# First experts from the 8x8 corner of the sums, with return columns, feed-forward output and dots reordered

## The edit

Head 0's first eight experts are searched among the 64 sums of the top eight of each half, since the largest eight of all 256 sums lie there; the second eight of each half are searched afterwards, in `whole_grid`, where the other sums are built and the corner, without the eight taken, is put back. The second eight's experts are made before the last column remainder (`norm4_11`), and the second tile's scale after the first dot. Return columns: their first two jobs move ahead of chunk 11's output, and one quarter of chunk 13 between the jobs. In the feed-forward output the first chunk's quarters go 1, 0, 2, 3, so that the first products write the other pair of banks. `hT` is allocated before `gains_xT`.

```diff
+        hT = [sb("hT_hi", ...), sb("hT_lo", ...)]
         gains_xT = sb("gains_xT", [P, G_COLS + TB * D])
-        hT = [sb("hT_hi", ...), sb("hT_lo", ...)]
...
+                if c == C_ATT - 1:
+                    hi_columns("ret", (0, 1), gain=G_RET)
                 chunk_out(c, c % 2, ...)
-            hi_columns("ret", gain=G_RET)
+            hi_at(13, n=512, quarters=(0,))
+            hi_columns("ret", (2, 3), gain=G_RET)
+            hi_at(13, n=512, quarters=(1, 2, 3))
             nc.scalar.preload_act_table(ACT.Sqrt)
-            hi_at(13, n=512)
...
-            lo_columns("ret", gain=G_RET)
-            lo_at(13, n=512)
+            lo_columns("ret", (0, 1), gain=G_RET)
+            lo_at(13, n=512, quarters=(0,))
+            lo_columns("ret", (2, 3), gain=G_RET)
+            lo_at(13, n=512, quarters=(1, 2, 3))
...
             def first_eight():
-                me.put(V.tensor_copy(tk_ixf[:], tk_ix[:]))
-                me.put(V.tensor_tensor(cand[:]...))                # 256 sums
+                me.put(V.tensor_copy(tk_ixf[:, :, 0:EIGHT], tk_ix[:, :, 0:EIGHT]))
+                me.put(sums(corner, EIGHT))                        # 64 sums
...
-                me.link(V.max_index(pos[:, 0:8], best[0][:, 0:8], cand[:]))
-                experts_of(0, 0, 8)
+                me.link(V.max_index(pos[:, 0:EIGHT], best[0][:, 0:EIGHT], corner))
+                experts_of(0, 0, EIGHT, side=EIGHT)
+
+            def whole_grid():
+                dve.sem_inc(dve_held, 1)
+                me.put(V.match_replace(corner_rest, best[0][:, 0:EIGHT], corner, -3.0e38))
+                both_halves(1)
+                me.settle()
+                me.put(V.tensor_copy(tk_ixf[:, :, EIGHT:TOPK], tk_ix[:, :, EIGHT:TOPK]))
+                me.link(sums(cand[:], TOPK))
+                me.put(V.tensor_copy(cand[:]...[:, 0:EIGHT, 0:EIGHT], corner_rest...))
...
             both_halves(0)
             one_lo_columns("mixed_11", 1, 1)
-            both_halves(1)
             first_eight()
             for q in range(4):
                 query_lo(0, q)
+            whole_grid()
             out2_row(1, 0)
             out2_row(1, 1)
+            second_eight()
             one_lo_columns("norm4_01", 0, 1)
-            second_eight()
+            experts_of(0, 8, TOPK)
             one_lo_columns("norm4_11", 1, 1)
             variance("norm4", 1)
-            experts_of(0, 8, TOPK)
-            peer_scale(1)
...
-                expert_head(n, ...)
+                expert_head(n, ..., then={} if n else {0: lambda: peer_scale(1)})
...
-                for q, b in [...] if last_f else [(q, b) for q in range(4) for b in range(TB)]:
+                quarters = (1, 0, 2, 3) if f == 0 else range(4)
+                if f == 0:
+                    tr_ready(n_ff)
+                for q, b in [...] if last_f else [(q, b) for q in quarters for b in range(TB)]:
...
-                    done(q, b, last)
+                    if f > 0 or q > 1:
+                        done(q, b, last)
+                    elif q == 0 and b == TB - 1:
+                        last.then_inc(w_used, 2)
```

## What the kernel has to compute

```python
# block 1: attention and retention, merged, then a gated feed-forward (ret @ w_ret_o, silu(gate)*up @ w_down)
merged = sigmoid(ga) * (att @ w_att_o) + sigmoid(gr) * (ret @ w_ret_o)
x = x + merged @ w_out
x = x + (silu(h @ w_gate) * (h @ w_up)) @ w_down
# block 2: gMLP and banded attention, then experts; for each block of 128 tokens and each of 8 heads:
q = (xb @ w_query).reshape(128, 8, 2, 128)
sc = einsum('thpd,hpkd->thpk', q, sub_keys)
s_top, i_top = top_k(sc, 16)                       # of 128 keys, for each of 2 halves
cand = s_top[:, :, 0, :, None] + s_top[:, :, 1, None, :]      # 16 x 16 sums
best, pos = top_k(cand.reshape(128, 8, 256), 16)
eidx = take_along_axis(i_top_0 * 128 + i_top_1, pos)          # 16 experts per token and head
g = softmax(best)
h = gelu(einsum('thkd,td->thk', expert_u[eidx], xb))
out = einsum('thk,thkd->td', g * h, expert_v[eidx])
```

## Baseline

| what | value |
|---|---|
| median of 3 runs | 1188.39 us (1187.71 to 1189.77) |
| profiled execution, its own time | 1187.22 us |
| profiled span | 1185.5 us |
| TensorE busy | 1056.2 us (89%) |
| VectorE busy | 809.5 us (68%) |
| DMA bytes | 369.50 MB, mean 312 GB/s |
| gathers, software queue | 273.46 MB, 56.0% of the engines' span |
| granted TensorE clock, mean | 0.986 |

### One profiled run, no edit

One profiled execution on the slowest core, in us unless ns is written; L12 is line 12 of the kernel. 1 busy time (PEld: TensorE's weight loads), 2 busy tenths in 40 slices (PEclk: granted clock), 3 DMA queues, 4 the chain that ended last, 5 costly groups with the idle time before them and its releaser, 6 DMA issues.

```text
span 1185.5 us, 13282 instructions
## 1 busy us (share of the span) xinstructions
PE 1056.2 (89%) x3820; PEld 662.6 (56%) x3820; DVE 809.5 (68%) x1695; ACT 612.8 (52%) x1347; POOL 319.0 (27%) x283
## 2 busy tenths in 40 slices
PE   8999999999999999997999998878777777877777
PEld 7788878888887877884545444423222222332232
DVE  5663656755545587878697787766776677667755
ACT  7464554454444466926564655445444444543453
POOL 1000000100000000013454544454545444554451
PEclk9999999999999999998999999998999999999999
DMA  8463337955534655569999999999999999999997
GB/s 321 144 208 110 125 124 236 321 179 177 177 117 154 223 189 204 178 213 389 386 420 422 421 421 422 421 422 421 420 422 421 421 419 422 414 423 421 423 422 292
DMA packets 95761, 369.50 MB, mean 312 GB/s; under 512 B 6544, under 2 KB 30104, under 8 KB 63072
## 3 DMA queue, kind: packets, MB, share of 16 engines
q0 software_dynamic: 38464, 273.46, 56.0%
q1 hardware_dynamic: 57248, 95.45, 23.8%
HBM read 367.82 MB, written 1.06 MB: 311 GB/s over the span
## 4 chain that ended last, share of the span: by engine, by line
PE 49%; DMA 20%; DVE 15%; issue 7%; POOL 4%; ACT 3%; SPq 1%; POOLq 0%; DVEq 0%; ACTq 0%
DMA uv_ring<-in_peer_uv,expert 19%; PE gemm L1682 12%; PE gemm L1684 12%; PE gemm L1683 12%; PE gemm L2092 8%; DVE uv_ring L1570 5%; POOL uv_ring L479 4%; PE trb L1676 2%; PE mmb L1764 1%; DVE hit L1519 1%; DVE hit L1517 1%; DVE picked L1520 1%; DMA x_sb<-in_x 1%; ACT diag L934 1%; DVE w_both L976 1%
## 5 line engine op out<-in xcount | busy, mean ns | idle before, releaser
L2092 PE MATMUL gemm<-uv_ring,diag 128*128 128x512 f32 x1020 | 488.3, 620 | 113.0 <-ACT diag L934 112.8
L479 POOL DMA_INDIRECT uv_ring<-in_peer_uv,expert x256 | 307.8, 1202 | 398.4 <-PE gemm L2092 269.4
L1570 DVE CUSTOM_DVE_ANT_0 uv_ring<-uv_ring,gains_xT 128x1024 f32<-128x1024 f32 x256 | 309.1, 1222 | 139.3 <-DMA uv_ring<-in_peer_uv,expert 139.2
L2092 PEld LDWEIGHTS gemm<-uv_ring,diag 128*128 128x128 f32 x1020 | 188.0, 195 | 385.7 <-ACT diag L934 211.7
L976 DVE TENSOR_TENSOR w_both<-raw,w_both 128x1024 fp32r<-128x1024 f32 (+1 forms) x184 | 193.1, 1061 | 153.0 <-ACT w_both L532 152.3
L532 ACT ACTIVATE w_both<-raw 128x1024 fp32r<-128x1024 f32 (+1 forms) x184 | 168.7, 927 | 184.2 <-PE gemm L1684 182.1
L1683 PE MATMUL gemm<-w_both,hT_hi 128*128 128x512 f32 (+1 forms) x592 | 230.1, 389 | 0.0
L1682 PE MATMUL gemm<-w_both,hT_hi 128*128 128x512 f32 (+1 forms) x544 | 218.4, 401 | 5.3 <-DVE w_both L976 5.1
L928 ACT ACTIVATE hid_g<-hid,scales 128x1 f32<-128x1 f32 x256 | 74.9, 293 | 282.0 <-DVE hid L1570 280.0
L1684 PE MATMUL gemm<-w_both,hT_lo 128*128 128x512 f32 (+1 forms) x544 | 211.3, 388 | 0.0
L1683 PEld LDWEIGHTS gemm<-w_both,hT_hi 128*128 128x128 f32 x592 | 112.0, 189 | 28.3 <-issue 7.0
(11 more groups left out here) (277 smaller groups left out, 902.1 us busy)
## 6 DMA issues: line engine op xcount, KB each, us to landing
raw<-in_w_in SPq DMA_DIRECT2D x30, 1024.0 KB, 5.0
raw<-in_w_gate SPq DMA_DIRECT2D x22, 512.0 KB, 3.7
raw<-in_w_up SPq DMA_DIRECT2D x22, 512.0 KB, 4.7
raw<-in_w_down SPq DMA_DIRECT2D x22, 512.0 KB, 3.2
raw<-in_w_out SPq DMA_DIRECT2D x8, 1024.0 KB, 4.9
uv_ring<-in_peer_uv,expert POOLq DMA_INDIRECT x258, 13.3
raw<-in_w_ret_o SPq DMA_DIRECT2D x4, 1024.0 KB, 5.1
raw<-in_peer_w_query SPq DMA_DIRECT2D x4, 1024.0 KB, 5.1
```

The source lines that it names most:

```text
L479: nc.gpsimd.indirect_dma_start(out=uv_ring[k % RING][:, 0:width], out_offset=None, in_=peer_uv, in_offset=bass.IndirectOffsetOnAxis(ap=exp ...
L1570: V.tensor_tensor_reduce(out=u_row, in0=u_row, in1=xn[:, b, :], scale=1.0, scalar=0.0, op0=ALU.mult, op1=ALU.add, accum_out=hid[par][:, k: ...
L2092: last = nc.tensor.matmul(gemm[2 * b + n][:], diag[k % 4][:], uv_ring[k % RING][:, D + n * CHUNK:D + (n + 1) * CHUNK], start=(begin and k ...
```

## Forecast, written ahead of the run

The prediction took the expert stage as bound by its transfers and TensorE as setting the time before the gathers; 2.0 + 1.4 + 2.3 = 5.7 us off 1188.4 gave 1182.7 us, range 1179.5 to 1186.3 us.

## Timing with the edit

New time over old: 0.9895, so faster.

The changed kernel takes 1176.14 us (median of 4 runs, 1174.76 to 1176.79) against 1188.05 us before (4 runs): 11.9 us less, a ratio of 0.9895 with a 95% interval of 0.9879 to 0.9910. The forecast was 1182.7 us, with 1179.5 us as its lower bound: the direction was right, half of the gain was not seen.

What follows compares the result with a forecast made beforehand.

Steps and rivals of the forecast that it cites:

- The step that failed: Allocating `hT` before `gains_xT`: the moved buffer should change nothing; no time was given for it.
- That the end moves with the gathers' start: Expert stage, 593 to 1175 us: DMA engines busy throughout at 421 GB/s, so the end follows the moment the gathers begin.
- Return columns and feed-forward quarters: Two TensorE waits before the gathers: reordering saves about 2 us on weight remainders, the quarter going first 1.4 us.
- The first term: TensorE, 150 to 440 us: of 2.7 us waiting for weight remainders about 2 us go, with small column-buffer waits beside.
- First experts: Head 0's search: second search off the path 1.3 us, smaller operations 1.0 us; gather 0 starts 2.3 us sooner.
- The two early gathers: Start of the gathers: the two that may start at once keep the DMA busy until the third may go.
- the forecast's strongest argument for a slower kernel: Other experts made early delay TensorE's product and gathers 6 onward; chunk 11's later output eats the first saving: 1189.0 us; slower 0.03.
- The three terms that were priced: Savings before the gathers: weight remainders 2.0 us, last feed-forward bank 1.4 us, first experts 2.3 us; sum 5.7 us.

## Afterwards

### Why the prediction missed, point by point

The main cause: about half of the gain, 5.7 of 11.9 us, comes from the line that moves the buffer `hT`. Moved alone in the kernel before, it brought 1188.76 to 1181.54 us (ratio 0.9946); the full change with `hT` put back to its old start (modulo 512 bytes) took 1181.88 us instead of 1176.14. The matmuls that load their stationary operand from `hT` follow each other at 227.8 ns instead of 232.3 on average, also where their order is unchanged; some 1,470 of them stand ahead of the gathers. What counts is the start of `hT` relative to that of the streamed weights: with the buffer of the weights moved by 128 bytes and `hT` left at its old start modulo 512, the step was 227.9 ns.

**The step that failed** is the sentence that the moved buffer should change nothing; the runs showed 5.7 us in its place (7.2 us with the buffer alone moved). It was set down without a price, as the diff changes no size and no instruction there, and no row of the profile of before looks like a wait: TensorE shows 100% busy in that stretch, at a granted clock of 1.00, the 2.4 GHz level, before and after. Yet that profile had the sign of it: the same shape of matmul kept 232 ns on `hT` and 227 ns on `ffT`. The latter on TensorE's timeline of the kernel before, ten steps in 2.27 us:

```profile
379.88 0.39 PE L1682 MATMUL gemm<-w_both,ffT_hi 128*128 128x512 f32 x1
...
382.15 0.39 PE L1683 MATMUL gemm<-w_both,ffT_hi 128*128 128x512 f32 x1
```

A comparison of the start-to-start times of equal matmuls on different buffers would have shown a cost of 5 ns each; what ended it could be learned only by a run. The page "SBUF — State Buffer" of the Trainium skill, section "Who interferes with whom", gives TensorE two independent read ports, one for the moving operand and one for the weight load, and says that TensorE never waits on anyone; as far as that would make the place of an operand free of cost, the measurement decides otherwise, since 128 bytes of shift made 232 ns of 227.

**That the end moves with the gathers' start** held within a microsecond or two. The transfers run at 420 to 421 GB/s in both kernels; in the profiled executions gather 0 starts 11.5 us earlier (528.30 to 516.76 us) and the end comes 10.6 us earlier, in the medians 11.9 us.

**Return columns and feed-forward quarters**, forecast as 2.0 + 1.4 us, measured 3.5 us at gather 2 with the buffer's old start. The wait for weight remainders behind the return columns (1.1 us) went, so did the two waits for column buffers (0.9 us), and the 1.5 us for the last feed-forward bank. The first term was thus made of two parts of about equal size, where the forecast had counted about 2 us as weight remainders and the column buffers as small waits beside them. By TensorE's lead behind each stage the return columns brought 2.5 us and the quarters 1.1 us: the quarters won the wait of 1.5 us and lost some 0.4 us again in the product behind it, for a reason that stays open. That the two add up as forecast is in part luck.

**First experts**, forecast as 2.3 us: the sequence became 2.3 us shorter (5.8 to 3.5 us), and an operation over 64 elements takes 0.22 us, as estimated. Gather 0 gained 1.9 us of this. With the old search and order of dots put back the kernel took 1178.95 us, 2.8 us more. The way to the end was only in part the one described: gathers 2 to 7 wait for TensorE products and gained nothing. The two early gathers did not keep the DMA busy until the third could go, as the forecast had it: from 518.5 to 521.5 us it moved some 203 GB/s, half of the later rate. Gather 6 even came 0.4 us later, the way of the forecast's strongest argument for a slower kernel (the other experts, made early, delay the product that gather 6 waits for); the cause of these 0.4 us was not tested apart. But the dots began 3.1 us sooner, which the forecast named beside the start, and with them gather 8 came 4.0 us sooner.

The three terms that were priced add up to 5.7 us forecast, and the full change with the old start of the buffer was faster by 0.54% (ratio 0.9946), some 6.4 us. The range missed because a changed line stood in the sum at nothing; the sizes that were off in the counted terms are a few tenths of a microsecond each.

### What to carry to other kernels

A line that only moves a buffer can be worth as much as the reordering beside it: when one feeds a long stream of matmuls, look at the start-to-start time of equal matmuls on different buffers, not at busy shares or waits, which show nothing here. In this kernel the starts of the stationary and the moving operand should differ by a multiple of 256 bytes within the partition; a small buffer of 128 bytes placed ahead was enough to win 6.0 us (1188.18 to 1182.23 us in the kernel before) or to lose 5.7 us (in the changed one). Shorten a search for its effect on the first consumer that frees a buffer, not only on the first issue.

### What the runs showed of the hardware

For back-to-back pairs of weight load and matmul (128 by 128 weights, 512 columns, float32r) ahead of the gathers, at a granted clock of 1.00 in the stretches looked at:

| stationary, start modulo 512 | moving, start modulo 512 | difference | mean step |
|---|---|---|---|
| `hT` 256 (before; also the changed kernel with a buffer of 128 bytes ahead) | 128 | 128 | 232.3 and 232.5 ns |
| `hT` 128 (the changed kernel; moved alone; 384 bytes ahead) | 128 | 0 | 227.8 ns |
| `hT` 384 (128 bytes ahead, in the kernel before) | 128 | 256 | 227.9 ns |
| `hT` 256, with `w_both` moved by 128 bytes | 256 | 0 | 227.9 ns |
| the same `hT` 256, streaming `out_hi` and `out_lo` | 128 | 128 | 233.2 ns |
| `ffT` 128, with `w_both` moved by 128 bytes | 256 | 128 | 232.4 ns |
| `ffT` 128 (before) | 128 | 0 | 226.9 ns |

In every pairing of this table a difference of 0 or 256 bytes gives the fast step and one of 128 either way the slow one. Why it is so is not shown, and smaller shifts than 128 bytes were not tried. In the expert stage, where products on `hT` come six matmuls at a time between the rows, the steps from one product on `query_hi` to the next average 230 to 232 ns in every kernel run here, whatever the starts: the table holds for the long streams ahead of the gathers only.

The page "TensorE: Matmul & The Clock Gate" of the Trainium skill, section "Back-to-back issue gap", gives N/2.4 + 2.5 ns for an isolated matmul at the full clock, which for 512 columns would be 215.8 ns, an estimate; the steps here, each with its weight load, are 11 ns above it at their best.

A side effect of the earlier dots lies in the clock. With the old search TensorE idled 4.58 us ahead of the first expert row, and the stretch from there was granted 0.55, near the 1.2 GHz level; with the new search it idled 1.46 us and kept 1.00, the 2.4 GHz level. The two stretches, old search first, each with the line of TensorE's timeline for the four matmuls of the first row:

```profile
535.70:539.50 3.80, 3.58 (x6) 1.68 (x7) 3.22 (x14) 3.06 (x7) 0.00 (x0) 0.55 1.01 425
535.92 3.55 PE L2105 MATMUL gemm<-uv_ring,diag 128*128 128x512 f32 x4 [4.58 <-ACT diag L937]
```

```profile
533.20:537.00 3.80, 3.80 (x15) 2.13 (x15) 2.92 (x12) 2.61 (x5) 2.89 (x3) 1.00 1.01 418
533.17 1.95 PE L2119 MATMUL gemm<-uv_ring,diag 128*128 128x512 f32 x4 [1.46 <-ACT diag L937]
```

The same four matmuls took 3.55 us at the lower clock and 1.95 us at the full one, so that the row that began 2.8 us sooner was done 4.4 us sooner (535.1 instead of 539.5 us). Gather 8 had waited for this row, and came 4.0 us sooner.
